# Eight bands instead of four in a decoder block's attention, with their sums on ScalarE

**Trace summary.** How to read it: one execution, slowest core, us unless ns; L and a number is a source line. 1 busy time by engine, 2 the same in 40 slices (tenths; PEclk the granted TensorE clock), 3 DMA queues, 4 the chain that set the end, 5 groups by cost and what they waited for, 6 DMA issues and landing times.

```text
span 2791.8 us, 37159 instructions
## 1 busy us (share of the span) xinstructions
PE 2777.1 (99%) x12535; PEld 2305.7 (83%) x12535; DVE 2256.6 (81%) x2704; ACT 1432.9 (51%) x1670; POOL 22.9 (1%) x57
## 2 busy tenths in 40 slices
PE   9999999999999999999999999999999999999998
PEld 7888888888888888888888888888888888888887
DVE  7777877787788999999998778687878778886896
ACT  6444444344445655556565445454545545554554
POOL 1000000000000000000000000000000000000000
PEclk9999999999999999999999999999999999999999
DMA  7655655666566666666667666676666666676665
GB/s 246 214 185 187 196 188 184 191 192 190 182 192 196 201 200 201 212 198 204 202 196 219 207 207 215 199 217 197 214 207 216 204 210 213 234 216 220 225 215 201
DMA packets 419811, 571.80 MB, mean 205 GB/s; under 512 B 26241, under 2 KB 289026, under 8 KB 419586
## 3 DMA queue, kind: packets, MB, share of 16 engines
q1 hardware_dynamic: 417618, 563.25, 63.9%
q0 software_dynamic: 2096, 7.30, 0.8%
HBM read 556.33 MB, written 7.87 MB: 202 GB/s over the span
## 4 chain that ended last, share of the span: by engine, by line
PE 99%; DVE 0%; ACT 0%; DMA 0%; issue 0%; DVEq 0%; SPq 0%; ACTq 0%
PE PS L1518 14%; PE PS L1520 14%; PE PS L1519 14%; PE QL L1657 14%; PE QL L1655 14%; PE QL L1656 14%; PE PS L1655 4%; PE PS L1656 4%; PE PS L1657 4%; PE QL L1561 1%; PE QL L1543 0%; DMA RP<-in_w_in 0%; PE PS L1543 0%; ACT QS L540 0%; PE QL L1497 0%; DVE QS L862 0%
## 5 line engine op out<-in xcount | busy, mean ns | idle before, releaser
L862 DVE TENSOR_TENSOR QS<-RP,QS 128x1024 fp32r<-128x1024 f32 x452 | 546.4, 1224 | 297.5 <-ACT QS L540 281.3
L540 ACT ACTIVATE QS<-RP 128x1024 fp32r<-128x1024 f32 x420 | 445.0, 1060 | 616.4 <-PE PS L1520 612.7
L1655 PE MATMUL QL<-QS,U 128*128 128x512 f32 x1566 | 611.0, 390 | 0.0
L1657 PE MATMUL QL<-QS,U 128*128 128x512 f32 x1566 | 610.2, 390 | 0.0
L1656 PE MATMUL QL<-QS,U 128*128 128x512 f32 x1566 | 609.9, 389 | 0.0
L1518 PE MATMUL PS<-QS,U 128*128 128x512 f32 x1276 | 504.2, 395 | 0.5 <-DVE QS L862 0.5
L1520 PE MATMUL PS<-QS,U 128*128 128x512 f32 x1276 | 497.5, 390 | 0.0
L1519 PE MATMUL PS<-QS,U 128*128 128x512 f32 x1276 | 497.4, 390 | 0.0
L656 ACT ACTIVATE QS<-QF 128x1024 fp32r<-128x1024 f32 (+1 forms) x266 | 263.1, 996 | 324.1 <-DVE QF L1187 194.4
L1657 PEld LDWEIGHTS QL<-QS,U 128*128 128x128 f32 x1566 | 294.1, 188 | 61.1
L1656 PEld LDWEIGHTS QL<-QS,U 128*128 128x128 f32 x1566 | 294.2, 188 | 60.7
(11 more groups left out here) (274 smaller groups left out, 3067.2 us busy)
## 6 DMA issues: line engine op xcount, KB each, us to landing
RP<-in_w_in SPq DMA_DIRECT2D x1024, 256.0 KB
RP<-in_w_in SPq DMA_DIRECT2D x256, 512.0 KB
RP<-in_w_out SPq DMA_DIRECT2D x128, 512.0 KB
RP<-in_w_branch_a SPq DMA_DIRECT2D x64, 512.0 KB
RP<-in_w_branch_b SPq DMA_DIRECT2D x64, 512.0 KB
QV<-QD POOLq DMA_DIRECT2D x24, 254.0 KB, 2.8
XR<-in_x SPq DMA_DIRECT2D x16, 256.0 KB, 4.5
XS<-in_x SPq DMA_DIRECT2D x7, 512.0 KB, 6.1
```

The source lines that it names most:

```text
L540: act.activation(WS[s][:, :, 0:OW], RAW[s][:, :, :], ACT.Copy).then_inc(hi_ready, 1)
L862: dve.tensor_tensor(WS[s][:, :, OW:2 * OW], RAW[s][:, :, :], WS[s][:, :, 0:OW], ALU.subtract).then_inc(lo_ready, 1)
L1655: pe.matmul(bank, top, w[:, 0:OW], start=start, stop=False)
L1657: return pe.matmul(bank, low, w[:, 0:OW], start=False, stop=stop)
```

**Old kernel.**

- profiled execution, its span: 2793.99 us, 2791.8 us
- busy of the span: TensorE, VectorE, ScalarE: 2777.1 us, 2256.6 us, 1432.9 us
- one pass (484 to 580 us): TensorE, VectorE, ScalarE: 96.00, 73.51, 41.96 us
- waits of TensorE in the whole span, all: 4.3 us
- one operation: `hi` L540: 1060 ns
- one operation: `produce` L991 (two a level), L997, L1007, L1009: 285, 419, 419, 426 ns
- one operation: `consume` L1020; scaling L1110: 448; 746 ns
- band reduction L1034; band subtraction L1038: 686; 693 ns
- move of a band, QV from QD, issue to landing: 2.8 us

**Task.**

```python
u = rmsnorm(h, norm_w[layer])
proj = jnp.einsum('btd,dc->btc', u, w_in[layer])
f = lb + (1.0 - lb) * jax.nn.sigmoid(a_f)
log_f, k = jnp.log(f), 1.0 - f
...
b = jnp.cumsum(gc, axis=2)
diff = b[:, :, :, None, :] - b[:, :, None, :, :]
decay = jnp.exp(jnp.where(causal, diff, -jnp.inf))
scores = jnp.einsum('bhtd,bhsd,bhtsd->bhts', qc, kc, decay)
o_intra = jnp.einsum('bhts,bhse->bhte', scores, vc)
...
o_a = rmsnorm(o_a, hgrn_norm_w[layer])
y_a = o_a * jax.nn.silu(a_g)
```

**Change tried.** The blocks of the bands become eight tokens (`L0 = 3`): eight bands, seven of which are moved, and five levels, each prepared one slot later and multiplied two chunks later on TensorE; the output products move from chunk 22 to 24, and the turn of the outputs from 27 to 28. The sum over the features moves from a reduction on VectorE to four activations on ScalarE that accumulate, one slot later, with products in two buffers; VectorE copies the sums into the diagonals another slot later.

```diff
@@ -29,16 +29,19 @@
 SLOTS = CD
 PERIOD = 256
 LEVELS = (1, 2, 4, 8, 16, 32, 64, 128)
-L0 = 2
+L0 = 3
 NL = len(LEVELS) - L0
 BANDS = 2 ** L0
-BAND_AT = {0: 0, 2: 1, 5: 2, 8: 3}
+SHIFT = 1
+LEVEL_CHUNKS = {4 + 2 * (n + SHIFT): n for n in range(L0, 7)} | {21: 7}
+LEVEL_SLOTS = {n + SHIFT: n for n in range(L0, 8)}
+READ_SLOTS = {n + SHIFT + 2: n for n in range(L0, 8)}
 EPS = 1e-6
 
 BLOCK_QF, BLOCK_VG, BLOCK_CH, BLOCK_BG = slice(0, 2), slice(2, 4), slice(5, 7), slice(4, 8, 3)
 G_A, G_B = 8 * BW, 8 * BW + D
 X_WITH = {0: 0, 2: 1, 3: 2, 4: 3, 6: 4, 8: 5, 10: 6, 12: 7}
-FQ_AT, FQ_FIRST = 22, 24
+FQ_AT, FQ_FIRST = 24, 24
 
 BRANCH = 2 * CD
 MERGE = 2 * CD + 2 * CB
@@ -176,7 +179,8 @@
         MASK = at("MASK", [P, 8 * P], region_a + 28 * 1024)
         OML = at("OML", [P, BW], region_y + (KB - 4) * 2 * T * 4)
         DT = at("DT", [P, 2, T], scr + 44 * T)
-        QD = at("QD", [P, 2, T], region_m)
+        QD = [GB[:, j, :].rearrange("p (b c) -> p b c", b=2) for j in range(2)]
+        QW = at("QW", [P, 2, T], region_m)
         QV = at("QV", [P, 2, T], region_m + 2 * T * 4)
         BIAS = [sb("BIAS", [P, OW]), TMP]
         IDN = sb("IDN", [P, P])
@@ -187,7 +191,7 @@
         OMLB = sb("OMLB", [P, 16])
         LT = sb("LT", [P, 48])
         SSQ = sb("SSQ", [P, 2, NM])
-        ST = sb("ST", [P, 24])
+        ST = sb("ST", [P, 32])
         RS = sb("RS", [P, 5, 4])
         EPT = sb("EPT", [P, 1])
         HW0 = VT2[:, 48:49]
@@ -231,6 +235,8 @@
         diag_gate = sem("diag_gate")
         band_ready = sem("band_ready")
         band_moved = sem("band_moved")
+        band_made = sem("band_made")
+        band_summed = sem("band_summed")
         x_turned = sem("x_turned")
         u_hi = sem("u_hi")
         u_ready = sem("u_ready")
@@ -523,7 +529,7 @@
             pool.dma_start(OML[:, :], L_DRAM.rearrange("h p -> (h p)").partition_broadcast(P)).then_inc(oml_loaded, 16)
             for n in range(NP * (BANDS - 1)):
                 pool.wait_ge(band_ready, n + 1)
-                pool.dma_start(QV[0:P - 1, :, :], QD[1:P, :, :]).then_inc(band_moved, 16)
+                pool.dma_start(QV[0:P - 1, :, :], QW[1:P, :, :]).then_inc(band_moved, 16)
 
 
         @block.scalar
@@ -555,7 +561,22 @@
                     act.activation(SQA[:, :], XS[:, 0, j * XW:(j + 1) * XW], ACT.Square,
                                    accum_out=SSQ[:, 0, j:j + 1]).then_inc(x_sq, 1)
 
+            def band_sums(a, j):
+
+                if j < BANDS - 1:
+                    act.wait_ge(band_ready, (BANDS - 1) * a + (j + 1))
+                else:
+                    act.wait_ge(band_made, a + 1)
+                for h in range(2):
+                    for b in range(2):
+                        at_g = 20 + 4 * (j % 2) + 2 * h + b
+                        part = QD[j % 2][:, b, h * P:(h + 1) * P]
+                        op = act.activation(part, part, ACT.Copy, accum_out=ST[:, at_g:at_g + 1])
+                op.then_inc(band_summed, 1)
+
             def attention(a, slot):
+                if 1 <= slot <= BANDS:
+                    band_sums(a, slot - 1)
                 if slot == 1:
 
                     act.wait_ge(drained, 2 * a + 2)
@@ -1029,15 +1050,22 @@
                 else:
                     dve.wait_ge(band_moved, 16 * ((BANDS - 1) * a + j))
                 q = GA[:, :, 0:T] if j == 0 else QV[:, :, :]
-                dve.tensor_tensor(QD[:, :, :], q, DT[:, :, :], ALU.mult)
-                after()
-                dve.tensor_reduce(ST[:, 20:24].rearrange("p (h b) -> p b h", b=2),
-                                  QD[:, :, :].rearrange("p b (h e) -> p b h e", h=2), AX.X, ALU.add)
-                after()
-                if j < BANDS - 1:
-                    dve.tensor_tensor(QD[:, :, :], q, QD[:, :, :], ALU.subtract).then_inc(band_ready, 1)
+                product = QD[j % 2]
+                op = dve.tensor_tensor(product, q, DT[:, :, :], ALU.mult)
+                if j == BANDS - 1:
+                    op.then_inc(band_made, 1)
+                else:
+                    after()
+                    dve.tensor_tensor(QW[:, :, :], q, product, ALU.subtract).then_inc(band_ready, 1)
+
+            def band_in(a, j):
+
+                dve.wait_ge(band_summed, BANDS * a + (j + 1))
+                dve.tensor_copy(ST[:, 28:32], ST[:, 20 + 4 * (j % 2):24 + 4 * (j % 2)])
+                after()
+                values = ST[:, 28:32].unsqueeze(2).broadcast_to([P, 4, P - j])
                 eye = IDN[:, 0:P - j].bitcast(U32).unsqueeze(1).broadcast_to([P, 4, P - j])
-                dve.copy_predicated(AD[:, :, j:P], eye, ST[:, 20:24].unsqueeze(2).broadcast_to([P, 4, P - j]))
+                dve.copy_predicated(AD[:, :, j:P], eye, values)
                 after()
 
             def scores(a):
@@ -1051,14 +1079,18 @@
 
                 if slot == 0:
                     dve.wait_ge(gate_f, a + 1)
-                if L0 + 2 <= slot < 10:
-                    consume(a, slot - 2)
-                if slot == 9:
+                if slot in READ_SLOTS:
+                    consume(a, READ_SLOTS[slot])
+                if 2 <= slot < BANDS + 2:
+                    band_in(a, slot - 2)
+                if slot == 10:
                     scores(a)
-                if slot < 8:
+                if slot < L0:
                     produce(slot)
-                if slot in BAND_AT:
-                    band(a, BAND_AT[slot])
+                if slot in LEVEL_SLOTS:
+                    produce(LEVEL_SLOTS[slot])
+                if slot < BANDS:
+                    band(a, slot)
                 if slot == 10:
                     dve.wait_ge(gate_g, a + 1)
                     dve.tensor_tensor(pair(SG), pair(SG), VG[:, :, T:2 * T], ALU.mult)
@@ -1113,9 +1145,9 @@
             def branch(i, chunk0, a=None, first=False, is_conv=False, last=False):
                 for slot in range(SLOTS):
                     for c in (2 * slot, 2 * slot + 1):
-                        if a is not None and c == 2 * slot + 1 and L0 + 2 <= slot < 10:
-                            dve.wait_ge(level_done, NL * a + (slot - L0 - 1))
-                        if a is not None and c == 19:
+                        if a is not None and c == 2 * slot + 1 and slot in READ_SLOTS:
+                            dve.wait_ge(level_done, NL * a + (READ_SLOTS[slot] - L0 + 1))
+                        if a is not None and c == 21:
                             dve.wait_ge(scores_turned, a + 1)
                         if not (first and slot < EARLY):
                             lo(chunk0 + BRANCH * i + c + RING, c % RING)
@@ -1545,8 +1577,8 @@
 
             def attention(a, c):
 
-                if (c % 2 == 0 and 4 + 2 * L0 <= c < 18) or c == 19:
-                    n = 7 if c == 19 else (c - 4) // 2
+                if c in LEVEL_CHUNKS:
+                    n = LEVEL_CHUNKS[c]
                     pe.wait_ge(level_ready, NL * a + (n - L0 + 1))
                     if n >= L0 + 2:
                         pe.wait_ge(level_read, NL * a + (n - L0 - 1))
@@ -1561,10 +1593,10 @@
                             op = pe.matmul(SC[n % 2][:, b * P:(b + 1) * P], KL[:, n % 2, b * P:(b + 1) * P],
                                            KL[:, n % 2, T + b * P:T + (b + 1) * P], start=True, stop=True)
                     op.then_inc(level_done, 1)
-                if c == 19:
+                if c == 21:
                     pe.wait_ge(level_read, NL * a + (NL - 1))
                     turn(SC[0], [CS[:, b, :] for b in range(2)], scores_turned)
-                if c == 22:
+                if c == 24:
                     pe.wait_ge(level_read, NL * a + NL)
                     pe.wait_ge(scores_ready, a + 1)
                     for h in range(2):
@@ -1575,7 +1607,7 @@
                         pe.matmul(o[1], AO[:, h, :], v[0], start=True, stop=False)
                         op = pe.matmul(o[1], AD[:, 2 * h + 1, :], v[1], start=False, stop=True)
                     op.then_inc(o_done, 1)
-                if c == 27:
+                if c == 28:
                     pe.wait_ge(o_ready, a + 1)
                     turn(SS, [O[:, g * P:(g + 1) * P] for g in range(4)], o_turned)
```

**Estimate beforehand.** TensorE was taken to bound the branches, waiting for almost nothing. From 2793.7 us, 3.6 saved by the removed level and 11 added by waits for VectorE gave 2801 us, range 2790 to 2810.

**After the run.** Change in run time: +0.16%.

The changed kernel takes 2798.19 us (median; 2797.5 to 2798.82) against 2793.86 us before: a ratio of 1.0016, 95% interval 1.001 to 1.0022. It is 4.3 us slower, though TensorE does less. The profiled execution took 2798.80 us, its span is 2797.1 us.

The account below looks back on a forecast made before the run.

Parts of the forecast that it names:

- The removed level: Level 2 leaves TensorE in each pair of heads: about 0.45 us a level, eight pairs save 3.6 us.
- some 5.5 were forecast: VectorE's added work per pair of heads: bands cost about 17.5 us instead of 10.6, level 2 gives back 1.4.
- 6.6, 6.6, 7.0 and 7.8 were forecast: VectorE's work in slots 4 to 7, in us, against TensorE's 5.4 for two chunks, 5.9 with a level.
- about 1.4 us of waits a pair, 11 us in all: TensorE's expected waits for the low part or a level, per pair of heads and over all pairs.
- the ring of four chunks: Chunk buffering between the engines, said to allow about the 7 us VectorE falls behind by chunk 20.
- small gaps: Gaps between dependent VectorE operations in slots 4 to 7, an estimated 1 us, coming out as TensorE waits.
- The strongest way to the other side: Case for not slower: the ring absorbs VectorE's debt, only the removed level shows, 2790.1 us; faster 0.06, same 0.36.

**Why the prediction came out as it did.**

Two terms first: a slot is the stretch in which TensorE takes two chunks of weights, and the remainder of a chunk (the prediction's low part) is what VectorE has to subtract before TensorE can start the chunk.

What bounds the kernel was read rightly: TensorE is the bound, and before the change it waited only 0.5 us in all for VectorE's remainders, so only what leaves TensorE can save time, and only a new wait of TensorE can cost any. The removed level was put at 3.6 us. With the change and two small edits that take VectorE's lateness away, the eight passes take 735.09 us for the 738.78 before, so it is worth 3.7.

The main cause of the measured loss is VectorE's program order. The change adds bands and their diagonals to VectorE faster than it takes reductions off, 4.8 us a pass (some 5.5 were forecast), and packs them into slots 4 to 7 of each pass: these take 6.7, 6.5, 7.0 and 8.0 us (6.6, 6.6, 7.0 and 7.8 were forecast) while TensorE takes 5.4 to 5.9. The remainder of chunk 20, the first behind these slots, then comes late, although the engine is only 82% busy over the span. This is shown: with a tiny copy of 0.16 us and its gap taken out of five slots, the kernel fell from 2798.19 to 2792.54 us; with ScalarE's sums left out it stayed, at 2798.38; and with the sums put back on VectorE it rose to 2843.47. All in all the waits cost 8.8 us: the passes take 743.90 us with the change, and 735.09 when VectorE is relieved. 8.8 less 3.7 is the 5.1 us that the trace shows. The two profiled executions are 4.8 us apart, since the time outside the span is 1.7 us where it was 2.2 and 0.2 us is added ahead of the passes; the medians differ by 4.3.

The term that was mis-sized is "about 1.4 us of waits a pair, 11 us in all". Measured, it is 0.8 us in each of the first seven passes, 3.3 in the last, and 8.8 in all. The forecast had VectorE some 7 us behind against about as much that the ring of four chunks allows, with the waits coming from small gaps of an estimated 1 us over the four slots. The gaps add far less: the slots take 28.2 us where the operations alone were put at 28.0. In the fourth pass VectorE starts slot 4 with 5.4 us in hand, loses 4.6, and has 0.8 left for a remainder of 1.2 us: the wait is a small difference of two large figures, so an error of a few tenths in either is half of the result. And the forecast overlooked that the last pass has an operation of 2.95 us on VectorE in slot 1, ahead of the crowded ones. Moved to a slot where VectorE idles 5.4 us, it gave 2.1 us back (2796.06 us). The two errors went in opposite directions, so it is partly luck that the sum came near: 2801 forecast, 2798.2 measured, inside the range. Slower, the side that was favoured with 0.58, is what came, though by 0.16% only; a loss of that size could as well be called the same, which had 0.36.

The strongest way to the other side, a ring that just absorbs the lateness so that only the removed level shows, is not what happened here, but it was close: without the tiny copies in five slots and with the long operation of the last pass moved, the kernel measures 2789.09 us, near the 2790.1 that was given for it.

The Trainium skill's page "PSUM — Partial Sum Buffer", section "Engine vs sequencer instructions", calls the queues of VectorE and ScalarE strict FIFO. The trace agrees: the remainder of chunk 20, whose input was ready at 434.96 us, starts at 440.62 behind eleven other operations of VectorE.

**What to carry to other kernels.**

Where a busy engine feeds the bounding one in program order, add up its work stretch by stretch against the time in which the bounding engine takes its input, and count how late it comes at the end of the crowded stretch: the average share says little, and a few tenths of a microsecond decide. Look at the last turn of a loop by itself, since extra work put there meets the same narrow places. And where the debt is small, a small cut (a copy of 0.16 us, one operation moved into idle time) turns a loss into a gain.

**What the runs showed of the hardware.**

Waits of TensorE can be followed by a lower clock, and then cost more than their length. With the sums on VectorE, TensorE waited no more than 2.2 us at a time and was busy for 21.22 of 25 us; behind that the granted clock fell to 0.66 over 5 us, and one chunk took 4.37 us where the same chunk took 2.85 a pass earlier (starts of the first products), though TensorE had waited much the same there, 22.32 us busy of 26. What decides between the two isn't shown. The page "TensorE: Matmul & The Clock Gate" of the Trainium skill, section "HAM oscillation — how this bites in real kernels", describes such falls in mid-kernel for long gaps of an idle TensorE; here they came with many short ones.

In the changed kernel an activation of 128 x 128 with accumulation costs ScalarE two records, about 0.29 and 0.19 us, which overlap in part: four of them follow each other at 0.29 us.
